# Feed-forward output of a hybrid decoder: high and low left tiles in one matmul of 512 columns

**Profiler page.** The page is one execution under the profiler, slowest core; times in us unless marked ns, Lnnn a source line. Parts: engine busy times, 40 slices in busy tenths (PEclk is TensorE's granted clock), DMA queues, the critical chain, the costliest instruction groups (busy, mean ns, idle before and its releaser), DMA issues.

```text
span 1924.1 us, 27006 instructions
## 1 busy us (share of the span) xinstructions
PE 1906.3 (99%) x10772; PEld 1664.5 (87%) x10772; DVE 1591.0 (83%) x1905; ACT 992.2 (52%) x1298; POOL 188.8 (10%) x164
## 2 busy tenths in 40 slices
PE   9999999999999999999999999999999999999998
PEld 7888899888888888888899888889997898888998
DVE  8988896986767859889896988989768768988985
ACT  6554555452434435545655555564568445555642
POOL 0000000000000032000000000000036440000000
PEclk9999999999999999999999999999999999999999
DMA  6776855231313333677845576784422018667852
GB/s 232 197 214 214 234 188 195 105 137 44 137 44 137 107 112 91 216 197 201 270 145 180 178 234 181 206 268 140 177 85 88 1 45 261 199 190 201 264 183 86
DMA packets 100524, 316.63 MB, mean 165 GB/s; under 512 B 5936, under 2 KB 14128, under 8 KB 97328
## 3 DMA queue, kind: packets, MB, share of 16 engines
q1 hardware_dynamic: 82704, 222.35, 32.5%
q0 software_dynamic: 17408, 92.28, 19.4%
q10 hardware_dynamic: 288, 0.29, 0.1%
HBM read 312.80 MB, written 94.37 MB: 212 GB/s over the span
## 4 chain that ended last, share of the span: by engine, by line
PE 91%; DVE 4%; ACT 1%; issue 1%; DMA 1%; POOL 1%; SPq 0%; DVEq 0%; POOLq 0%; ACTq 0%
PE bank L2855 13%; PE bank L2857 13%; PE bank L2856 13%; PE bank L3028 7%; PE bank L3030 7%; PE bank L3029 7%; PE bank L2847 4%; PE bank L2849 4%; PE bank L2848 4%; PE bank L3084 3%; PE bank L3086 3%; PE bank L3085 3%; PE bank L2961 2%; PE bank L3095 1%; PE bank L3347 1%
## 5 line engine op out<-in xcount | busy, mean ns | idle before, releaser
L1212 ACT ACTIVATE part_hi<-quad_w 128x1024 fp32r<-128x1024 f32 x280 | 293.2, 1064 | 278.5 <-PE bank L2857 195.8
L1825 DVE TENSOR_TENSOR part_lo<-quad_w,part_hi 128x1024 fp32r<-128x1024 f32 x280 | 329.8, 1217 | 23.6 <-ACT part_hi L1212 23.4
L2855 PE MATMUL bank<-part_hi,s_hi 128*128 128x512 f32 x640 | 252.5, 394 | 0.7 <-DVE part_lo L1825 0.6
L2857 PE MATMUL bank<-part_hi,s_lo 128*128 128x512 f32 x640 | 249.6, 390 | 0.0
L2856 PE MATMUL bank<-part_lo,s_hi 128*128 128x512 f32 x640 | 249.3, 390 | 0.0
L2855 PE MATMUL bank<-part_hi,xn_hi 128*128 128x512 f32 x608 | 237.6, 391 | 0.8 <-DVE part_lo L1877 0.8
L2857 PE MATMUL bank<-part_hi,xn_lo 128*128 128x512 f32 x608 | 236.7, 389 | 0.0
L2856 PE MATMUL bank<-part_lo,xn_hi 128*128 128x512 f32 x608 | 236.7, 389 | 0.0
L1992 DVE TENSOR_TENSOR quad_w<-quad_w,quad_w 128x1024 f32<-128x1024 f32 x160 | 188.5, 1216 | 1.1
L1239 ACT ACTIVATE part_hi<-quad_w 128x1024 fp32r<-128x1024 f32 x84 | 87.0, 1058 | 148.5 <-PE bank L2849 105.9
L2857 PEld LDWEIGHTS bank<-part_hi,s_lo 128*128 128x128 f32 x640 | 120.1, 188 | 25.2
(11 more groups left out here) (411 smaller groups left out, 5023.3 us busy)
## 6 DMA issues: line engine op xcount, KB each, us to landing
quad_w<-w_ffn_in SPq DMA_DIRECT2D x80, 1024.0 KB, 7.5
t_sums<-w_ffn_out POOLq DMA_DIRECT2D x48, 1408.0 KB, 10.2
t_sums<-t_sums POOLq DMA_DIRECT2D x16, 1408.0 KB, 6.5
quad_w<-w_ret_in SPq DMA_DIRECT2D x14, 1024.0 KB, 7.5
first_raw<-w_ffn_out SPq DMA_DIRECT2D x16, 704.0 KB, 8.2
out_raw_C<-t_sums SPq DMA_DIRECT2D x12, 704.0 KB, 4.3
rest_raw<-w_ffn_in SPq DMA_DIRECT2D x32, 256.0 KB, 5.8
quad_w<-w_ret_in SPq DMA_DIRECT2D x16, 512.0 KB, 5.0
```

Source lines behind the costliest of these rows:

```text
L1212: nc.scalar.activation(in_four(part_hi[part_slot(h)]), source, copy).then_inc(part_hi_made, 1)
L1825: nc.vector.tensor_tensor(in_four(part_lo[part_slot(h)]), source, in_four(part_hi[part_slot(h)]).bitcast(FP32), ALU.subtract)\
L2855: mm(to, hi, in_four(part_hi[slot])[:, :, part], start=start, stop=False, skip_group_check=joins)
L2857: return mm(to, lo, in_four(part_hi[slot])[:, :, part], start=False, stop=stop, skip_group_check=joins)
```

**Old kernel.**

- median of three runs: 1926.12 us
- the profiled execution's own time, and its span: 1926.12 us, 1924.1 us
- granted TensorE clock: 0.998 of full speed
- TensorE matmuls busy: 1906.3 us (99% of the span)
- weight loads busy: 1664.5 us (87%)
- VectorE busy: 1591.0 us (83%)
- ScalarE busy: 992.2 us (52%)
- TensorE's part of the chain that ended last: 91%
- idle time of TensorE before the high-by-high matmuls of place C (L3028, 220 of them): 0.0 us

**Reference program.**

```python
D_MODEL, SEQ, DEPTH, D_FF = 1024, 512, 2, 2816

def swiglu(h, w_in, w_out):
    gate, up = jnp.split(h @ w_in, 2, axis=-1)
    return (jax.nn.silu(gate) * up) @ w_out

def reference(x, ...):
    for layer in range(DEPTH):
        x = x + 0.5 * swiglu(rmsnorm(x, norm_ffn1[layer]), w_ffn1_in[layer], w_ffn1_out[layer])
        h = rmsnorm(x, norm_mix[layer])
        x = x + (retention(h, ...) if layer % 2 == 0 else dsa_attention(h, ...))
        x = x + 0.5 * swiglu(rmsnorm(x, norm_ffn2[layer]), w_ffn2_in[layer], w_ffn2_out[layer])
    return rmsnorm(x, final_norm)
```

**Change tried.** One matmul of 512 columns multiplies the high weights of a step by the left tile's high and low parts, which lie in one arena and are read as two runs of 256 columns. It writes a whole bank; the third matmul sums into the first half, and `add_out` adds both halves to the residual stream in two operations. A tile so takes a bank of its own: Y has banks 0 to 3, V and Z share 4 to 7, and `S1T1` waits for the P2 additions. The last tile of chain Z in the last sublayer keeps matmuls of 256 columns. VectorE's order is changed: the P1, P2, P6 and P7 additions are placed between low parts, those of P5 and the sum S4 come after those of P7, and `first_s1` moves behind the last addition. `rest` of a following feed-forward sublayer is made earlier.

```diff
+    def one_width(s, chain, dt):
+        return chain == "Z" and s == len(SUBLAYERS) - 1 and dt == OUT_TILES - 1
...
+    def left_parts(p, k):
+        both = sorted([left_hi_at[p % 2] + 4 * HALF_SEQ * k, left_low_at(p, k)])
+        return bass.AP(left_arena, (both[0] - arena_at) // 4,
+                       [[arena_width, P], [(both[1] - both[0]) // 4, 2], [1, HALF_SEQ]])
...
     def out_bank(s, chain, dt):
-        first = {"Y": 0, "V": 2, "Z": 4}[chain]
-        if s + 1 < len(SUBLAYERS) and SUBLAYERS[s + 1] == "ret":
-            first = {"Y": 0, "V": 4, "Z": 2}[chain]
-        return first + dt // 2, dt % 2
+        return dt if chain == "Y" else upper_banks(s)[dt]
...
# out_step
-                        mm(to, w_hi_k, left_hi_k, start=first_in, stop=False, skip_group_check=joins)
-                        mm(to, w_hi_k, left_lo_k, start=False, stop=False, skip_group_check=joins)
+                        if one_width(s, chain, dt):
+                            mm(to, w_hi_k, left_hi_k, start=first_in, stop=False, skip_group_check=joins)
+                            mm(to, w_hi_k, left_low_tile(p, k), start=False, stop=False, skip_group_check=joins)
+                        else:
+                            mm(both.rearrange("p (n t) -> p n t", n=2), w_hi_k, left_parts(p, k),
+                               start=first_in, stop=False, skip_group_check=joins)
                         done = mm(to, w_lo_k, left_hi_k, start=False, stop=last_in, skip_group_check=joins)
...
# out_step, waits
+                    elif name == "S1T1":
+                        pe.wait_ge(x_added, x_added_count(s, f"x11 P2 {ab}"))
...
# add_out
-                    done = nc.vector.scalar_tensor_tensor(to, made, factor, to, ALU.mult, ALU.add)
+                    done = nc.vector.scalar_tensor_tensor(to, made[:, :, 0], factor, to, ALU.mult, ALU.add)
+                    if not one_width(s, chain, a):
+                        link(done)
+                        done = nc.vector.scalar_tensor_tensor(to, made[:, :, 1], factor, to, ALU.mult, ALU.add)
...
# VectorE's order
-                add_out("x11", 0, two[0], "P1", 0.5)
                 out_low(4)
                 out_low(5)
                 left_low(1, 0)
                 left_low(1, 1)
+                add_out("x11", 0, two[0], "P1", 0.5)
                 sum_left("S1")
...
                 left_low(5, 0)
+                add_out("x22", 4, two[0], "P7", -0.5)
                 out_low(20)
                 left_low(5, 1)
                 out_low(21)
+                add_out("x22", 4, two[1], "P7", -0.5)
                 out_low(22)
+                sum_left("S4")
                 out_low(23)
+                dve.wait_ge(x_added, x_added_count(s, "x22 P7 b"))
+                for piece in pieces(s, "Z"):
+                    add_out("x22", 2, piece, "P5", 0.5)
...
-                    if following == "ret":
-                        for k in range(HALF_CHUNKS):
-                            first_s1(s + 1, k)
...
                     if following == "ret":
                         split_ret("k", 0, 0)
                         split_ret("k", 0, 1)
+                        for k in range(HALF_CHUNKS):
+                            first_s1(s + 1, k)
```

More of the change, by code:

```diff
@@ L97 @@
 LEFTS = sum(len(b) for b in LEFT_BATCHES)
-X_ADDS = ["x11 P1 a", "x11 P1 b", "x11 P2 a", "x11 P2 b", "x22 P5 a", "x22 P5 b",
-          "x12 P6 a", "x12 P6 b", "x22 P7 a", "x22 P7 b"]
+X_ADDS = ["x11 P1 a", "x11 P1 b", "x11 P2 a", "x11 P2 b", "x12 P6 a", "x12 P6 b",
+          "x22 P7 a", "x22 P7 b", "x22 P5 a", "x22 P5 b"]
 RET_PART = UNIT // 2
@@ L229, in build @@
     gated_raw = at("gated_raw", gated_at, FF_TILES * SEQ)
-    gated_lo = at("gated_lo", gated_at, FF_TILES * SEQ, FP32R)
     room = gated_at + FF_TILES * chunk
@@ L252, in build @@
     left_lo_at = (room + left_size, stream_at + 2 * place_size)
-    left_hi = [at(f"left_hi{n}", a, HALF_TILES * HALF_SEQ, FP32R)
-               for n, a in enumerate((room, room + 2 * left_size))]
-    left_lo = [at(f"left_lo{n}", a, HALF_TILES * HALF_SEQ, FP32R) for n, a in enumerate(left_lo_at)]
+    left_hi_at = (room, room + 2 * left_size)
     place_at = {"A": room + 3 * left_size, "B": room + 4 * left_size, "C": room + 5 * left_size,
@@ L267, in build, with of_arena @@
     left_sum = at("left_sum", left_sum_at, HALF_TILES * HALF_SEQ)
+    arena_at = left_lo_at[1]
+    arena_width = (left_hi_at[1] + left_size - arena_at) // 4
+    left_arena = at("left_arena", arena_at, arena_width, FP32R)
+    def of_arena(offset, width):
+        return left_arena[:, (offset - arena_at) // 4:(offset - arena_at) // 4 + width]
+    left_hi = [of_arena(a, HALF_TILES * HALF_SEQ) for a in left_hi_at]
+    left_lo = [of_arena(a, HALF_TILES * HALF_SEQ) for a in left_lo_at]
+    gated_lo = of_arena(gated_at, FF_TILES * SEQ)
     assert left_sum_at + left_size <= post + 16384
@@ L375, in build @@
     t_sums = nc.dram_tensor("t_sums", (SUBLAYERS.count("ffn") * len(T_SUMS) * OUT_TILES, P, OUT_UNIT), FP32).ap()
-    bank = [ctx.enter_context(nc.psum_tensor(f"bank{n}", [P, SEQ], FP32)) for n in range(8)]
+    banks = ctx.enter_context(nc.psum_tensor("banks", [P, 8 * SEQ], FP32))
+    bank = [banks[:, SEQ * n:SEQ * (n + 1)] for n in range(8)]
     def sem(name):
@@ L623, in left_low_of, with left_low_at, left_low_tile @@
         return gated_tiles(gated_lo, half, tokens, *LEFT_BATCHES[p][j])
-    def left_low_tile(p, k):
+    def left_low_at(p, k):
         name = OUT_PRODUCTS[p]
         if name in ("x11w11", "x12w21", "S1T1", "S2T2"):
-            return cols(left_lo[p % 2], k, HALF_SEQ)
+            return left_lo_at[p % 2] + 4 * HALF_SEQ * k
         half, tokens = {"S3T3": (0, 0), "x22T4": (1, 1), "S4w22": (1, 0)}[name]
-        return cols(gated_lo, HALF_TILES * half + k)[:, HALF_SEQ * tokens:HALF_SEQ * (tokens + 1)]
+        return gated_at + chunk * (HALF_TILES * half + k) + 4 * HALF_SEQ * tokens
+    def left_parts(p, k):
+        both = sorted([left_hi_at[p % 2] + 4 * HALF_SEQ * k, left_low_at(p, k)])
+        return bass.AP(left_arena, (both[0] - arena_at) // 4,
+                       [[arena_width, P], [(both[1] - both[0]) // 4, 2], [1, HALF_SEQ]])
+    def left_low_tile(p, k):
+        return bass.AP(left_arena, (left_low_at(p, k) - arena_at) // 4, [[arena_width, P], [1, HALF_SEQ]])
+    def one_width(s, chain, dt):
+        return chain == "Z" and s == len(SUBLAYERS) - 1 and dt == OUT_TILES - 1
     def chain_of(p):
@@ L640, in pieces, with upper_banks, turned_bank @@
         return [(0, 2), (2, 3), (3, 4)] if chain == "Z" and s == len(SUBLAYERS) - 1 else [(0, 2), (2, 4)]
+    def upper_banks(s):
+        return (4, 5, 6, 7) if s + 1 < len(SUBLAYERS) and SUBLAYERS[s + 1] == "ret" else (6, 7, 4, 5)
     def out_bank(s, chain, dt):
-        if chain == "Z" and s == len(SUBLAYERS) - 1 and dt == OUT_TILES - 1:
-            return 6, 0
-        first = {"Y": 0, "V": 2, "Z": 4}[chain]
-        if s + 1 < len(SUBLAYERS) and SUBLAYERS[s + 1] == "ret":
-            first = {"Y": 0, "V": 4, "Z": 2}[chain]
-        return first + dt // 2, dt % 2
+        return dt if chain == "Y" else upper_banks(s)[dt]
+    def turned_bank(s, g, half, n):
+        return 6 + n if g < GROUPS - 1 else upper_banks(s)[2 * half + n]
     def x_adds(s):
-        return [n for n in X_ADDS if "P5" not in n][:4] + [f"x22 P5 {a}" for a, _ in pieces(s, "Z")] + X_ADDS[6:]
+        return X_ADDS[:8] + [f"x22 P5 {a}" for a, _ in pieces(s, "Z")]
     def x_added_count(s, name):
@@ L1219, in rest @@
             elif s > 0 and SUBLAYERS[s - 1] == "ffn":
-                act.wait_ge(unit_done, FIRST_UNIT[s] - (1 if h < 2 else 0))
+                act.wait_ge(unit_done, FIRST_UNIT[s] - (2 if h < 2 else 0))
             split_part(ffn_of(s), h, rest_part(s, h))
@@ L1337, in store_turned @@
                         nc.scalar.activation(to[:, first:first + 2, HALF_SEQ * half:HALF_SEQ * (half + 1)],
-                                             bank[6 + n][:, :].rearrange("p (n t) -> p n t", n=2), copy)\
+                                             bank[turned_bank(s, g, half, n)].rearrange("p (n t) -> p n t", n=2),
+                                             copy)\
                             .then_inc(gated_stored, 1)
@@ L1521, in _ @@
                         split_unit(u0 + OUT_STEPS)
+                    elif following == "ffn":
+                        rest(s + 1, 0)
                     residual(s, 4)
                     residual(s, 5)
+                    if following == "ffn":
+                        rest(s + 1, 1)
                     square(4)
                     square(5)
[L1526 to L1529, removed]
+                    if following == "dsa":
                         raw, hi, _ = unit_bufs(u0 + OUT_STEPS + 1)
@@ L2138, in add_out @@
                     (a, b), chain = piece, chain_of(p)
-                    n, first = out_bank(s, chain, a)
+                    n = out_bank(s, chain, a)
```

(65 more changed lines are left out.)

**Outcome.** Run time stayed within half a per cent, up by 0.33%.

The changed kernel takes 1932.19 us (median of seven runs, 1930.39 to 1935.79) against 1926.5 us for the kernel before in the same session: a ratio of 1.0033, 95% interval 1.0024 to 1.0042. It is slower, and about 21 us above the forecast.

A forecast was written before the change was run, and what follows sets the result against it. The prediction took TensorE to bound the feed-forward output stages. It summed 1926.1 - 15.7 (shorter steps) + 0.5 (exposed at borders) to about 1911 us, predicting 1911.0 us, between 1908.5 and 1915.5 us.

The forecast's parts named there:

- A step of three matmuls, 360 ns, becomes 347, and 1,210 steps give 15.7 us: Feed-forward output stages: one matmul of 512 columns replaces two of 256, saving 13 ns a step, 15.7 us in all.
- VectorE's lead bears 37 us of doubled additions: Output stages: 56 additions doubled at 0.68 us each; VectorE's lead, ready at 252.42 us for use at 256.05, absorbs them.
- The reordering moves S4 and the P5 additions to where VectorE has idle time: Output stage after 290 us: VectorE has idle time again, and the P5 additions and S4 move there; no separate size.
- 0.5 us stays exposed, from one longer addition at three borders: Three borders to a next sublayer: longer last addition, at most 0.7 us each, partly returned by first_s1; 0.5 us in all.
- The other side: First half of each output stage: VectorE's added work makes TensorE wait, about 1947.5 us if all lands; slower given 0.04.

**Why the prediction was wrong.**

**The main cause.** VectorE became late at the end of each feed-forward output stage, and TensorE waited for it there and at the border behind it. Two parts of the change did it together: doubled additions, and the sum S4 and the P5 additions moved behind P7. With S4 and P5 put back alone the kernel took 1916.2 us, with the additions halved alone (and so a part of the result left out) 1915.2, with both 1912.0, against 1932.2 as changed and 1926.3 to 1926.5 before. The new order costs 0.5 us in the kernel before (not clear of noise), 3.1 us with wide matmuls and single additions (1.8 between the two profiled executions), and 16.0 us with doubled ones. It is a reserve that is used up once: in the first stage VectorE had 5.32 us of idle time ahead of the last but one low part, the order used 4.74 of it, and what the doubling added after that landed on TensorE. Not all of the 16.0 us need be these two delays. Of the 19.8 us between the profiled executions of the changed kernel and of the one with S4 and P5 put back, 2.1 us are waits behind a late transfer of weights, and 2.9 us come from steps that ran at a slower rhythm; whether the delays have a part in these 5 us is not shown.

| matmuls | additions | S4 and P5 | time |
|---|---|---|---|
| 256 columns | single | early (kernel before) | 1926.26 us |
| 256 columns | single | late | 1926.78 us |
| 512 columns | single | early | 1912.03 us |
| 512 columns | single | late | 1915.15 us |
| 512 columns | doubled | early | 1916.21 us |
| 512 columns | doubled | late (the change) | 1932.19 us |

(The last row is from a session in which the kernel before took 1926.5 us.)

**Step by step.**

- *A step of three matmuls, 360 ns, becomes 347, and 1,210 steps give 15.7 us.* The mechanism was right. A step is now a matmul of 512 columns and one of 256, and at the end of the third stage six of them took 2.08 us, 347 ns each. With both delays of VectorE undone the kernel gained 14.2 us. In the profiled execution of the changed kernel the units became shorter by only 11.65 us, because in the first stage and most of the last a step took 353 to 354 ns. The Trainium skill (TensorE: Matmul & The Clock Gate, "Wait — 56ns, not 53.3ns?") gives a matmul its columns at 2.4 GHz and about 2.5 ns. By that one matmul less would save 2.5 ns a step, an estimated 3 us. The traces disagree: 120 ns for 256 columns and 227 for 512 leave 13 ns for each matmul here beyond its columns, and the measurement decides.
- *VectorE's lead bears 37 us of doubled additions.* Their size was right (56 times 0.68 us is 38.1, and VectorE is busy 38.4 us longer), and in the first half of the stage the lead did bear them, barely: the low part of unit 6 that was ready 3.6 us early was now 0.7 us early. At the end of the stage, with S4 and P5 there too, it did not.
- *The reordering moves S4 and the P5 additions to where VectorE has idle time.* This is the step that failed. VectorE did its work in the order of its program, and the idle time lay ahead of the second P7 addition, which waits for unit 19 (the twentieth of the 28 output tiles); work placed behind that wait did not fill it. VectorE stood idle 1.88, 2.44 and 1.07 us between 293 and 311 us of the first stage, began S4 only at 313.88, and did it and P5 where it had no time left: the first addition of the sixth product came at 327.20 us in place of 320.07. With S4 and P5 put back, S4 began at 292.86 us and that addition at 319.02.
- *0.5 us stays exposed, from one longer addition at three borders.* This is the term of the sum that was mis-sized by it: the gaps between units grew by 8.25 us and the stretches from one output stage to the next by 12.67 us, 20.9 us together. At a border it is not one addition that is late but the whole chain of additions, splits and squares that had queued up behind the reserve. The sum of the profiled execution is then -11.65 + 8.25 + 12.67 + 0.6 at the kernel's start and end, 9.9 us slower, where -15.7 + 0.5 was forecast.
- *The other side: TensorE waits for VectorE in the first half of the stage, 1947.5 us if all 37 us landed.* The direction was named and the place was not. In the first half the trace has two waits for a low left part, 2.1 us together, and both stand behind weights that landed late (13.4 and 13.7 us after the stage's first matmul); the two kernels with wide matmuls and single additions have such a wait too, of 0.6 and 0.7 us. The rest of the 20.9 us, about 19, was lost at the end of the stage and behind it.

The doubling also has a price that the old order does not remove: with S4 and P5 early the kernel with doubled additions is 4.2 us slower than with single ones, and its trace has 2.8 us of TensorE waiting at the borders for xn_lo, the low parts of the next sublayer's input. Whether the parts of the change that stayed in every one of these kernels cost anything was not measured by itself; with both delays undone 1.5 us of the forecast 15.7 are missing, and in the profiled execution the slower rhythm of the last stage alone accounts for about 1.1 of them.

**What to carry to other kernels.**

VectorE's idle time here was of use only to what stood ahead of the wait that made it idle; to move work "into the gap", look on which side of the wait it will stand. A lead is a reserve that several edits draw on: an edit that measures as free (moving S4 and P5 alone cost 0.5 us here) may have used it up, and the next one pays the full price. Put the time an engine is early at the last hand-over of a stage beside the sum of all that the change delays there: before the change the low part of the last unit was ready 3.7, 2.6 and 3.4 us early in the three stages that then waited, and 4.7 us in the one that did not. Count the faster partner's earlier deadline too: TensorE was ready for that unit of the first stage at 338.06 us in place of 339.40.

**What the runs showed of the hardware that was not expected.**

The same alternation of matmuls of 512 and 256 columns ran in two rhythms at full granted clock (1.00 in a window of each): about 347 ns and about 353 ns a step. In three output stages the slower one followed a wait of 0.6 to 0.9 us at unit 4 (the fifth of the 28 output tiles), in a fourth, behind 1.2 us, the faster one did. In the last stage of all four kernels with wide matmuls (the changed one and three with parts of the change undone) the steps behind the first of the two units left at 256 columns ran at the slower rhythm; where nothing waited this stage took 109.84 us in place of 108.46, of which the two narrow units explain only some 0.3 us. Why is not shown.

One wait cost more than its length. TensorE timeline of the changed kernel at the border between two feed-forward sublayers, then the window with its granted clock (the value behind POOL):

```profile
1076.65 0.63 PE L2886 MATMUL banks<-part_hi,xn_hi 128*128 128x512 f32 x1 [2.34 <-DVE part_lo L1855]
1077.07 0.63 PE L2887 MATMUL banks<-part_lo,xn_hi 128*128 128x512 f32 x1
...
1080.06 0.50 PE L2888 MATMUL banks<-part_hi,xn_lo 128*128 128x512 f32 x1
```

```profile
1076.60:1080.40 3.80, 3.75 (x10) 2.94 (x10) 3.80 (x7) 0.00 (x0) 2.45 (x2) 0.55 0.00 0
```

After eight matmuls of one column (0.95 us) and 2.34 us of idle time the matmuls start every 426 ns (3.41 us for eight) in place of 227: the clock was at 1.2 in place of 2.4 GHz, and eight matmuls cost 1.6 us more. After a wait of 2.83 us that ended at 1406.35 us, with matmuls of 512 columns right ahead of it, they ran at full speed (granted clock 1.00 from 1404 to 1412 us). The Trainium skill (TensorE: Matmul & The Clock Gate, "What's actually happening") says that the clock is throttled by default and that activity releases it; this trace shows such a fall behind one wait and none behind another.
